# Decay matrix of a gated DeltaNet block: the broadcast of the decay columns moved from a TensorE product with ones to a DRAM round trip, with a GpSimd mask and a ScalarE exponential with bias

### Which function is being tuned?

```python
q, k, v = l2norm(heads(q)), l2norm(heads(k)), heads(v)
gc = jnp.cumsum(g, axis=-1)
strict = idx[:, None] > idx[None, :]
diff = gc[..., :, None] - gc[..., None, :]
decay = jnp.exp(jnp.where(causal, diff, -jnp.inf))
k_beta = k * beta[..., None]
A = jnp.where(strict, jnp.einsum('bhnid,bhnjd->bhnij', k_beta, k) * decay, 0.0)
T = lax.linalg.triangular_solve(eye + A, jnp.broadcast_to(eye, A.shape),
                                left_side=True, lower=True)
```

### What was edited?

The diagonals, the product with ones and VectorE's subtraction are gone for the keys (the own queries keep theirs). SyncE writes the 1,024 decay values of a block to DRAM, one 4-byte value for each (token, column) pair at a transposed place, waits until they have landed, and reads them back broadcast to all 128 partitions (128 x 1,024). GpSimd fills the masked part with 1e30, and ScalarE takes exp(gc - c) with gc as a bias for each partition, head by head (4 instructions of 128x128 in place of one of 128x512). The two transposes of keys come ahead of the two of values, and squares, sums, roots and scales each one slot earlier. The spread tiles share the memory of z_mat.

```diff
-TOKENS_AT = {2: ("k", 0), 3: ("v", 0), 4: ("k", 1), 5: ("v", 1)}
-SQUARES_AT, SUMS_AT, ROOTS_AT, SCALES_AT = 5, 6, 7, 8
-DECAY_AT, GRAM_AT = {10: 0, 12: 1}, {11: 0, 13: 1}
-KEYS_AT = {9: 0, 11: 1}
+TOKENS_AT = {2: ("k", 0), 3: ("k", 1), 4: ("v", 0), 5: ("v", 1)}
+SQUARES_AT, SUMS_AT, ROOTS_AT, SCALES_AT = 4, 5, 6, 7
+SPREAD_AT, MASK_AT, DECAY_AT, GRAM_AT = 7, 8, {10: 0, 11: 1}, {11: 0, 13: 1}
+KEYS_AT = {8: 0, 9: 1}
...
+        spread = [sb(f"spread{i}", [P, CPB * NH, P], at=z_at + i * 4 * K) for i in range(2)]
...
+        decay_dram = [nc.dram_tensor(f"decay{i}", (P * CPB * NH,), f32, kind="Internal").ap() for i in range(2)]
...
+                def decay_step(b):
+
+                    sp.wait_ge(S["kscale"], 4 * b + 1)
+                    sp.dma_start(decay_dram[b % 2].rearrange("(x t) -> t x", t=P), g_blk("c", b),
+                                 allow_slow_non_contiguous=True)\
+                        .then_inc(S["decay_out"], 16)
+                    sp.wait_ge(S["decay_out"], 16 * (b + 1))
+                    if b >= 2:
+                        sp.wait_ge(S["off_full"], levels_done(b - 2))
+                    sp.dma_start(flat(spread[b % 2][:, :, :]),
+                                 decay_dram[b % 2].rearrange("(o x) -> o x", o=1).broadcast_to([P, P * CPB * NH]))\
+                        .then_inc(S["decay_in"], 16)
...
+                        if 0 <= p + 1 < NBLK and s == SPREAD_AT:
+                            decay_step(p + 1)
...
                         if kind == "k":
                             if c == 0:
-                                pe.wait_ge(S["silu_done"], 2 * b + 2)
+                                pe.wait_ge(S["silu_done"], 2 * b + 1)
                                 if b:
                                     pe.wait_ge(S["a_ready"], CPB * b)
                             else:
-                                pe.wait_ge(S["vb_ready"], n)
+                                pe.wait_ge(S["kd_raw"], n)
                             src, done = k_t[b % 4], "kt_full"
                         else:
-                            pe.wait_ge(S["kd_raw"], n + 1)
+                            if c == 0:
+                                pe.wait_ge(S["silu_done"], 2 * b + 2)
+                                pe.wait_ge(S["kd_raw"], CPB * (b + 1))
+                            else:
+                                pe.wait_ge(S["vb_ready"], n)
                             src, done = v_t[b % 2], "vt_full"
...
-                    elif s in DECAY_AT:
-
-                        n = CPB * b + DECAY_AT[s]
-                        pe.wait_ge(S["diag_ready"], n + 1)
+                    elif s in GRAM_AT:
+                        n = CPB * b + GRAM_AT[s]
                         if n % CPB:
                             pe.wait_ge(S["a_ready"], n)
                         else:
                             pe.wait_ge(S["vb_ready"], CPB * (b + 1))
-                        nc.tensor.matmul(PS[:, B_MAKE, :], const("ones"),
-                                         flat(z_mat[b % 2][:, DECAY_AT[s], :, :]),
-                                         start=True, stop=True).then_inc(S["cb_full"], 1)
-                    elif s in GRAM_AT:
-                        n = CPB * b + GRAM_AT[s]
-                        pe.wait_ge(S["em_ready"], n + 1)
...
-                        act.wait_ge(S["em_ready"], CPB * b + c + 1)
-                        act.activation(flat(e_mat[c][:, :, :]), flat(e_mat[c][:, :, :]), ACT.Exp,
-                                       scale=-1.0).then_inc(S["e_ready"], 1)
+                        act.wait_ge(S["decay_cut"], b + 1)
+                        if b:
+                            act.wait_ge(S["a_ready"], CPB * (b - 1) + c + 1)
+                        for hd in range(NH):
+                            last = act.activation(e_mat[c][:, hd, :], spread[b % 2][:, c * NH + hd, :], ACT.Exp,
+                                                  bias=g_of("gc", CPB * b + c)[:, hd:hd + 1], scale=-1.0)
+                        last.then_inc(S["e_ready"], 1)
...
-                    if s == SCALES_AT:
-
-                        pool.wait_ge(S["kscale"], 4 * b + 1)
-                        for c in range(CPB):
-                            pool.tensor_tensor(z_mat[b % 2][:, c, :, :], over_heads(const("ident")),
-                                               over_tokens(g_of("c", CPB * b + c)), ALU.mult)\
-                                .then_inc(S["diag_ready"], 1)
+                    if s == MASK_AT:
+
+                        pool.wait_ge(S["decay_in"], 16 * (b + 1))
+                        pool.affine_select(out=spread[b % 2][:, :, :], in_=spread[b % 2][:, :, :],
+                                           pattern=[[0, CPB * NH], [-1, P]], base=0, channel_multiplier=1,
+                                           compare_op=ALU.is_gt, fill=1e30).then_inc(S["decay_cut"], 1)
...
-                    if s in DECAY_AT:
-
-                        c = DECAY_AT[s]
-                        n = CPB * b + c
-                        dve.wait_ge(S["cb_full"], n + 1)
-                        for hd in range(NH):
-                            last = dve.scalar_tensor_tensor(e_mat[c][:, hd, :], heads(B_MAKE)[:, hd, :],
-                                                            g_of("gc", n)[:, hd:hd + 1], const("after"),
-                                                            ALU.subtract, ALU.max)
-                        last.then_inc(S["em_ready"], 1)
```

More of the change, by code:

```diff
@@ L273, in block_kernel @@
                      "kt_full vt_full kd_raw vb_ready ksq_ready kss_ready kln_ready krn_ready "
-                     "kscale kdec_ready diag_ready cb_full em_ready e_ready gram_full a_ready "
+                     "kscale kdec_ready decay_out decay_in decay_cut e_ready gram_full a_ready "
                      "zeros_made zeros_out tri_out tri_in tri_ready inv_zeroed inv_ready tri_step inv_out inv_in y_full y_ready off_full x_ready zt_full z_ready "
```

### What did one profiled run look like?

The page is one execution under the profiler, slowest core; times in us unless marked ns, Lnnn a source line. Parts: engine busy times, 40 slices in busy tenths (PEclk is TensorE's granted clock), DMA queues, the critical chain, the costliest instruction groups (busy, mean ns, idle before and its releaser), DMA issues.

```text
span 891.8 us, 16090 instructions; the slowest of 8 cores (881.8 to 891.8 us)
## 1 busy us (share of the span) xinstructions
PE 805.9 (90%) x6348; PEld 752.5 (84%) x6348; DVE 474.7 (53%) x1294; ACT 435.6 (49%) x870; POOL 346.8 (39%) x176
## 2 busy tenths in 40 slices
PE   2698899999999999888687999999997999999996
PEld 2697899999999999788687888888875999999995
DVE  2567788989889888888657433143123110110103
ACT  4456565556474646547233453345443443444432
POOL 1700000000000000423434556577624688888881
PEclk9899999999999999999798899999979899999998
DMA  9230212121212122343344433435406355555541
GB/s 257 74 96 24 55 51 55 51 55 33 74 28 61 35 58 78 121 122 99 98 122 122 121 101 136 142 119 190 165 0 189 118 188 187 182 183 186 187 142 49
DMA packets 68603, 97.03 MB, mean 109 GB/s; under 512 B 29232, under 2 KB 47792, under 8 KB 68528
## 3 DMA queue, kind: packets, MB, share of 16 engines
q1 hardware_dynamic: 68528, 96.00, 35.0%
HBM read 89.17 MB, written 6.82 MB: 108 GB/s over the span
## 4 chain that ended last, share of the span: by engine, by line
PE 62%; DVE 21%; DMA 7%; ACT 4%; issue 3%; SPq 2%; DVEq 0%; ACTq 0%
PE PS L563 15%; PE PS L564 15%; PE PS L565 15%; DVE tri_terms L1691 4%; DMA x_mat<-inv 3%; DMA w_raw<-in_w_units 3%; DVE inv L1695 3%; DVE k_t L1591 2%; PE PS L737 2%; PE PS L766 2%; PE PS L718 2%; PE PS L580 2%; PE PS L734 1%; DMA inv<-inv 1%; PE PS L677 1%
## 5 line engine op out<-in xcount | busy, mean ns | idle before, releaser
L1432 POOL TENSOR_TENSOR w_lo<-w_raw,w_hi 128x1024 fp32r<-128x1024 f32 x134 | 323.8, 2433 | 235.8 <-ACT w_hi L1063 235.8
L563 PE MATMUL PS<-xt_hi,w_hi 128*128 128x260 f32 (+1 forms) x704 | 218.3, 310 | 0.8 <-ACT z_own L1264 0.8
L564 PE MATMUL PS<-xt_lo,w_hi 128*128 128x260 f32 (+1 forms) x704 | 202.0, 287 | 0.0
L565 PE MATMUL PS<-xt_hi,w_lo 128*128 128x260 f32 (+1 forms) x704 | 201.6, 286 | 0.0
L1063 ACT ACTIVATE w_hi<-w_raw 128x1024 fp32r<-128x1024 f32 x134 | 137.3, 1050 | 9.1 <-DMA w_raw<-in_w_units 9.0
L563 PEld LDWEIGHTS PS<-xt_hi,w_hi 128*128 128x128 f32 x704 | 136.5, 194 | 5.9 <-issue 5.2
L564 PEld LDWEIGHTS PS<-xt_lo,w_hi 128*128 128x128 f32 x704 | 136.4, 194 | 4.1 <-issue 4.1
L565 PEld LDWEIGHTS PS<-xt_hi,w_lo 128*128 128x128 f32 x704 | 135.9, 193 | 0.0
L563 PE MATMUL PS<-mt_hi,w_hi 128*128 128x256 f32 x416 | 118.7, 285 | 1.7 <-DVE mt_lo L1515 1.1
L564 PE MATMUL PS<-mt_lo,w_hi 128*128 128x256 f32 x416 | 118.6, 285 | 0.0
L565 PE MATMUL PS<-mt_hi,w_lo 128*128 128x256 f32 x416 | 118.6, 285 | 0.0
(11 more groups left out here) (244 smaller groups left out, 1560.8 us busy)
## 6 DMA issues: line engine op xcount, KB each, us to landing
w_raw<-in_w_units SPq DMA_DIRECT2D x134, 512.0 KB, 3.6
x_in<-in_x SPq DMA_DIRECT2D x16, 512.0 KB, 4.1
tri<-a_mat SPq DMA_DIRECT2D x16, 256.0 KB, 2.6
x_mat<-inv SPq DMA_DIRECT2D x8, 512.0 KB, 4.3
inv<-x_mat SPq DMA_DIRECT2D x2, 512.0 KB, 6.1
tri<-tri SPq DMA_DIRECT2D x32, 32.0 KB, 2.4
x_in<-in_mem SPq DMA_DIRECT2D x2, 512.0 KB, 3.8
h<-in_x SPq DMA_DIRECT2D x2, 512.0 KB, 7.2
```

The source lines that it names most:

```text
L563: nc.tensor.matmul(dst, a_hi, b_hi, start=first, stop=False)
L564: nc.tensor.matmul(dst, a_hi, b_lo, start=False, stop=False)
L565: return nc.tensor.matmul(dst, a_lo, b_hi, start=False, stop=last)
L1432: pool.tensor_tensor(w_lo[s][:, :], w_raw[s][:, :], w_hi[s][:, :].bitcast(f32), ALU.subtract).then_inc(S["w_lo"], 1)
```

### How long did it take before?

| | before |
|---|---|
| median of 3 runs | 895.27 us (893.86 to 937.27) |
| profiled execution | 894.06 us |
| its span, slowest core | 891.8 us |
| busy PE / PEld | 805.9 / 752.5 us |
| busy DVE / ACT / POOL | 474.7 / 435.6 / 346.8 us |
| chain that ended last | PE 62%, DVE 21%, DMA 7%, ACT 4%, issue 3% |

### What was expected?

The prediction took TensorE to bound the kernel, busy 48.64 us of a 49 us steady period. It summed 895.3 - 12.4 (products removed) + 1 (first block) = 884 us; likeliest 883 us, range 872 to 897.

### Did it help?

New time over old: 1.1314, so slower.

| | before | after |
|---|---|---|
| median of 4 runs | 895.8 us (893.86 to 937.27) | 1014.74 us (1010.34 to 1060.09) |
| ratio after / before | | 1.1314, 95% interval 1.1281 to 1.1348 |
| slowest core's span, profiled | 891.8 us | 1008.1 us |
| busy PE / DVE / ACT / POOL | 805.9 / 474.7 / 435.6 / 346.8 us | 817.1 / 446.8 / 443.1 / 338.8 us |

The change made the kernel 13% slower, 118 us.

A forecast was written before the change was run, and what follows sets the result against it.

The forecast's parts named there:

- the length of the write: SyncE's DRAM write of a block's decay values: about 3 us, estimated from a neighbour's small pieces that took 2.16 us.
- write and broadcast read together: Round trip after VectorE's state update: write about 3 us, read about 4, issue some 1; just fits before ScalarE's exponential.
- the other side: Slow single-value write or mask stalls ScalarE, then VectorE: 2.5 us longer per period, about 915 us; slower by over 2%: 0.10.
- the first block: Round trip in the first block, where less work covers it: 1 us of loss allowed.
- Taking away TensorE's products with ones: TensorE, slots 9 to 16: two products removed, 1.77 us a block; seven blocks counted, 12.4 us saved.
- The new order of transposes and scales: TensorE's transposes: may cost some tenths of a microsecond a block and save as much; both set at nothing.
- The mask: GpSimd's mask in the round trip: 2.4 us, what GpSimd's work of a period took before.

### Why was the prediction wrong?

The prediction said 883 us (872 to 897) with 10% for slower by over 2%; the time was 1014.7 us.

**The step that failed: the length of the write.** I sized the DRAM write of 1,024 single values at about 3 us, from a neighbouring transfer of 64-byte pieces that took 2.16 us. It took 9 to 22 us, and write and broadcast read together 23 to 28 us where I had counted about 8 with issue. This is the main cause of the outcome: with the same values written as 128 rows of 32 bytes, and all else of the change kept but the layout that mask and exponential read, the kernel took 894.3 us in place of 1014.7, the write 1.4 us in six of the eight blocks (3.2 and 4.5 us in the others) and the read 3.7 to 5.2 us. Packing the values transposed, four bytes at a time into one 4 KB place, cost the 118 us. The same 1,024 pieces in the same order but 512 bytes apart landed in 3.1 us (median), so the number of pieces does not explain it; their lying together does. The Trainium skill's page "DMA: Bandwidth & Descriptors", section "Specifications", says that transfers under 512 bytes are done as read-modify-write. That would fit pieces that share a place and must follow one another, but no run here shows that step itself, and small size alone did not make the far-apart write slow. The same page's section "Rules for kernel authors" says that a strided last dimension becomes one descriptor for each element; the trace agrees, with a packet of 4 bytes for each of the 1,024 values.

**A term that was not in the sum: what the write does to others.** The kernel before, with the scattered write added and read by nobody, took 954.5 and 960.9 us where it had taken about 895, and still 945.7 us when SyncE did not wait for the write: 50 to 65 us are lost without any engine needing the values. How the write holds the engines stays open. In the trace of the first of these kernels TensorE stands 4.32 us between two transposes with nothing to wait for that the profile shows, while an instruction load takes 3.5 us in place of about 1.1. But the lengthened instruction loads add up to only some 10 us on that core and to 5 us where SyncE does not wait, so by their recorded times they are not the whole; waits before a load's first packet would not show in them, and no run took them away alone. If these 50 to 65 us are the same in the changed kernel, which no run shows, the other half comes from the chain: GpSimd waits for the read, ScalarE in its slot 10 for the mask (149.7 us in all, where it had waited 50.9 us for VectorE before), VectorE for ScalarE (101.8 us), TensorE for z_mat, which ScalarE makes late (54.1 us).

**The price of the other side.** The prediction did name a slow write as the strongest way to lose, but priced it at 2.5 us a period, 915 us. The traces show some 17 us for each of five steady periods and 19 us for the first block, where 1 us had been allowed. ScalarE had idled 4.17 us before its exponential in the kernel before; write and read took 15 to 20 us more than the 8 us counted for them, which uses up this slack, and every later slot moves.

**What held, in part by luck.** Taking away TensorE's products with ones was counted as 12.4 us. With the write in rows the median core took about 875 us against 887 us before, on two dies alone: 12 us less. But the sum came from other places than counted, so that it fits is luck. In a steady period 0.8 us was saved where 1.77 us had been counted; the last two periods gave 6.9 us where 1.77 had been counted for one of them and nothing for the other. Part of the shortfall is the round trip: in the one period where its write took 3.2 us it stands in the chain and only 0.2 us was saved. The rest is open. The new order of transposes and scales was set at nothing, and alone it took 893.6 us, no more than before; but its five steady periods were 2.8 us longer and its last two 1.9 us shorter. The mask was counted at 2.4 us and took 1.09 us.

### What carries over to other kernels?

Before an exchange of axes goes through DRAM, size the write by its pieces and by where they fall, not by its bytes: let each partition write its own contiguous row, and do the exchange on the reading side, in an engine's access pattern (here for 0.9 to 1.9 us more of mask and 0.14 us more for each exponential). A write in single values should be timed once by itself, and once in the kernel with nobody reading it, for what the rest does meanwhile. And when a stage is handed to another path, compare the new path's full latency with the slack of the engine that waits, in its own order: one late slot moves every later one.

### What did the runs show of the hardware?

- A DRAM write of 4 KB in 1,024 single values at neighbouring addresses: 9 to 22 us to landing. In 128 rows of 32 bytes: 1.4 us in six blocks, 3.2 and 4.5 us in two. In single values 512 bytes apart: 2.6 to 7.4 us.
- In the packet records of six such writes of one core all pieces were done within 0.7 to 1.5 us, and the completion came 8 to 21 us after the last of them. Where it came after 9 to 11 us, the 512 KB read of the same place issued on it took 16 to 19 us, in place of 3.7 to 5.2 us behind a write in rows.
- From its issue to the landing of the read behind it, loads of the instruction queue (16 KB) took up to 6.0 us in place of about 1.1 us. In kernels with this write engines show idle time with no releaser ("issue", "remote"), up to 10.5 us at a time where nobody reads the values; a part of such a wait can be one that they had before.
- GpSimd's mask of 128x1024 takes 1.09 us with rows of 128 innermost in its pattern and 2.0 to 3.0 us with rows of 8, the memory contiguous both times; ScalarE's exponential of 128x128 from SBUF takes 389 ns from contiguous values and 524 ns from values 32 bytes apart.
